# One pass of a hybrid attention and Fourier layer: a head's loads are issued at TensorE's last output of the head before it in the same buffer, half of its values in mid-head, and kept keys are turned and copied earlier in a step

### What is the reference?

```python
N_HEADS_GLA, HEAD_DK, HEAD_DV = 4, 128, 256

def _gla_scan(q, k, v, g, s0):
    # o_t = q_t^T S_t, S_t = diag(exp(g_t)) S_{t-1} + k_t v_t^T   (chunked)
    ...
    scores = jnp.where(mask, jnp.einsum('bnihd,bnjhd->bnhij', q_dec, k_inv), 0.0)
    o_intra = jnp.einsum('bnhij,bnjhe->bnihe', scores, vc)
    d_state = jnp.einsum('bnjhd,bnjhe->bnhde', k_to_end, vc)
    ...
    o_inter = jnp.einsum('bnihd,bnhde->bnihe', q_dec, s_prev)
    ...

o_f, s_f = _gla_scan(q, k, v, g_f, s_f0)
o_b, s_b = _gla_scan(q[:, ::-1], k[:, ::-1], v[:, ::-1], g_b[:, ::-1], s_b0)
o = (o_f + o_b[:, ::-1]).astype(x.dtype)
o = _rmsnorm(o, gla_norm_g).reshape(B, T, GLA_VDIM) * jax.nn.silu(gate_a)
```

### What does the change do?

At the fourth block of head h SyncE now waits for the ninth output of head h and issues the loads of nine of the value chunks of head h+2. At the fifth block it waits for the last output of head h and issues the loads of keys, remaining values and queries of head h+2 (for h = 2: those of `uf`), and only then waits for the gated block and issues its store. The gates' load (for h = 2: that of `tab_e_raw`) follows that store. Within a step, TensorE turns the first kept key ahead of the output and the others right behind it, and ScalarE copies the first ahead of the square and the others behind it.

```diff
--- before.py
+++ after.py
@@ -202,6 +202,9 @@
 
         KEPT_PLACES = [*range(LT - 1, 0, -1), NT - 1, LT]
         KEPT_STEP = (4, 4, 5, 5, 6, 6, *range(7, NT))
+
+
+        V_FIRST = 9
 
         def chunk_at(head, x):
             return x if head % 2 == 0 else (LT if x < LT else LT + NT) - 1 - x
@@ -729,42 +732,70 @@
             for n in (n_v, n_v + 1):
                 sp.wait_ge(s_ost[n % 2], 16 * stored_before(n + 2))
 
-            def load_head(head):
+            def load_values(head, a, z):
+                sp.dma_start(v_ld[head % 2][:, a:z, :], v_dram[head, :, a:z]).then_inc(s_vl[head % 2], 16)
+
+            def load_first_values(head):
+
+                load_values(head, *((0, V_FIRST) if head % 2 == 0 else (LT - V_FIRST, LT)))
+
+            def load_keys(head):
+
                 n, d = head % 2, kept_way(head)
-                if head:
-                    sp.dma_start(kk[n][:, d, :], qk_dec[4 + head, :, d]).then_inc(s_kl[n], 16)
-                for a, z in (((12, 16), (0, 12), (16, NT)) if head == 0 else ((0, NT),)):
-                    sp.dma_start(v_ld[n][:, a:z, :], v_dram[head, :, a:z]).then_inc(s_v12 if a == 12 else s_vl[n], 16)
-                    if a == 12:
-                        store_pair(LAST)
+                sp.dma_start(kk[n][:, d, :], qk_dec[4 + head, :, d]).then_inc(s_kl[n], 16)
+                if head % 2 == 0:
+                    load_values(head, V_FIRST, NT)
+                else:
+                    load_values(head, 0, LT - V_FIRST)
+                    load_values(head, LT, NT)
+                load_queries(head)
+
+            def load_queries(head):
+                n, d = head % 2, kept_way(head)
                 sp.dma_start(kk[n][:, 1 - d, :], qk_dec[4 + head, :, 1 - d]).then_inc(s_ql[n], 16)
                 sp.dma_start(qd[n][:, :, :], qk_dec[head]).then_inc(s_ql[n], 16)
-                sp.dma_start(ga_ld[n][:, :, :], ga_dram[2 * head:2 * head + 2].rearrange("e p n -> p e n")).then_inc(s_gl[n], 16)
+
+            def load_gates(head):
+                sp.dma_start(ga_ld[head % 2][:, :, :], ga_dram[2 * head:2 * head + 2].rearrange("e p n -> p e n")
+                             ).then_inc(s_gl[head % 2], 16)
 
             def store_state(head, d):
                 sp.dma_start(io[("new_fwd", "new_bwd")[d]][head], fin[:, head % 2, d, :]).then_inc(s_fst, 16)
 
-            load_head(0)
+            sp.dma_start(v_ld[0][:, 12:16, :], v_dram[0, :, 12:16]).then_inc(s_v12, 16)
+            store_pair(LAST)
+            load_values(0, 0, 12)
+            load_values(0, 16, NT)
+            load_queries(0)
+            load_gates(0)
             for n in range(2):
                 sp.wait_ge(s_ost[n], 16 * stored_before(LAST + 1 + (LAST + 1 + n) % 2))
             sp.wait_ge(s_ql[0], 32)
-            load_head(1)
+            load_keys(1)
+            load_first_values(1)
+            load_gates(1)
             sp.wait_ge(s_pu, NKEPT)
             store_state(0, kept_way(0))
             for head in range(HEADS):
-                if head:
-                    sp.wait_ge(s_gt, NT * head)
-                    if head + 1 < HEADS:
-                        load_head(head + 1)
-                    else:
-                        for g in range(GROUPS):
-                            sp.dma_start(uf[:, g, :], u_dram[g]).then_inc(s_big[g], 16)
-                        sp.dma_start(tab_e_raw[:, :, :, :], io["tab_e"]).then_inc(s_tab_e, 16)
                 for b in range(NB):
                     t0, n = head_tokens(head, b)
+                    if b == 3 and head + 2 < HEADS:
+                        sp.wait_ge(s_o, NT * head + V_FIRST)
+                        load_first_values(head + 2)
+                    if b == NB - 1 and head + 2 <= HEADS:
+                        sp.wait_ge(s_o, NT * head + NT)
+                        if head + 2 < HEADS:
+                            load_keys(head + 2)
+                        else:
+                            for g in range(GROUPS):
+                                sp.dma_start(uf[:, g, :], u_dram[g]).then_inc(s_big[g], 16)
                     sp.wait_ge(s_gt, NT * head + BLOCKS[b][0] // P + n // P)
                     sp.dma_start(og_dram[2 * head:2 * head + 2, :, t0:t0 + n].rearrange("e p n -> p e n"),
                                  og[:, b % 2, :, 0:n]).then_inc(s_ogst[b % 2], 16)
+                if head + 2 < HEADS:
+                    load_gates(head + 2)
+                elif head + 2 == HEADS:
+                    sp.dma_start(tab_e_raw[:, :, :, :], io["tab_e"]).then_inc(s_tab_e, 16)
                 sp.wait_ge(s_pu, STEP_TERMS[NT * head + NT - 1].stop)
                 store_state(head, 1 - kept_way(head))
                 if head + 1 < HEADS:
@@ -1317,13 +1348,15 @@
                     k_out(run + 1)
                 if s + 1 < len(STEPS):
                     scale_queries(s + 1)
+                if others:
+                    k_out(others[0] + 1)
                 o = bank[2 + s % 2][:, 0:DV]
                 if s:
                     act.wait_ge(s_on, s)
                 act.wait_ge(s_o, s + 1)
                 act.activation(junk2[:, :], o, ACT.Square, accum_out=rms[:, 0:1]).then_inc(s_sq2, 1)
-                if others:
-                    k_out(others[0] + 1)
+                for g in others[1:]:
+                    k_out(g + 1)
                 act.wait_ge(s_sq2, s + 1)
                 act.activation(rms[:, 1:2], rms[:, 0:1], ACT.Ln, scale=1.0 / DV, bias=EPS).then_inc(s_ln2, 1)
                 act.wait_ge(s_ln2, s + 1)
@@ -1332,8 +1365,6 @@
                     act.wait_ge(s_ot, s - 1)
                 act.wait_ge(s_rs2, s + 1)
                 act.activation(on[:, s % 2, :], o, ACT.Copy, scale=rms[:, 1:2]).then_inc(s_on, 1)
-                for g in others[1:]:
-                    k_out(g + 1)
 
             act.wait_ge(s_tab_e, 16)
             act.activation(tab_e[0][:, :, :, :], tab_e_raw[:, :, :, :], ACT.Copy).then_inc(s_pwh, 1)
@@ -2077,7 +2108,7 @@
                 elif g == 4:
                     pe.wait_ge(s_vl[0], 32)
                 elif kind == "kept" and x == KEPT_PLACES[0]:
-                    pe.wait_ge(s_vl[head % 2], 16 * (head // 2 + 1) + (16 if head % 2 == 0 else 0))
+                    pe.wait_ge(s_vl[head % 2], 48 * (head // 2 + 1) if head % 2 else 32 * (head // 2 + 1))
                 if g > 1:
                     pe.wait_ge(s_pu, g - 1)
                 pe.wait_ge(s_kin, g + 1)
@@ -2141,14 +2172,16 @@
                     scores(s + 1)
                 if run is not None:
                     state_term(run)
-                output(s)
                 for g in others[:1]:
                     turn(g + 1)
+                output(s)
+                for g in others[1:]:
+                    turn(g + 1)
+                for g in others[:1]:
                     state_term(g)
                 if s:
                     turn_output(s - 1)
                 for g in others[1:]:
-                    turn(g + 1)
                     state_term(g)
 
             pe.wait_ge(s_cb, NT * HEADS)
```

### What does the profiler show before the change?

How to read it: one execution, slowest core, us unless ns; L and a number is a source line. 1 busy time by engine, 2 the same in 40 slices (tenths; PEclk the granted TensorE clock), 3 DMA queues, 4 the chain that set the end, 5 groups by cost and what they waited for, 6 DMA issues and landing times.

```text
span 2010.2 us, 30170 instructions
## 1 busy us (share of the span) xinstructions
PE 1948.9 (97%) x10585; PEld 1781.4 (89%) x10585; DVE 1001.7 (50%) x1854; ACT 884.0 (44%) x1905; POOL 576.7 (29%) x643
## 2 busy tenths in 40 slices
PE   7899999999999999999999989999999999999997
PEld 2899999999999999999999787778888888898886
DVE  3778787783444434544444226556675422333333
ACT  3555667753445564344554226556743001112222
POOL 0236643233333312433440000000941032331122
PEclk9899999999999999999999999999999999999999
DMA  6578778767878887677888766543547666664333
GB/s 276 199 262 288 280 289 309 291 242 251 280 257 282 272 299 257 219 267 270 262 275 303 265 246 283 231 190 118 201 153 264 223 211 215 210 207 163 129 125 126
DMA packets 164523, 476.90 MB, mean 237 GB/s; under 512 B 14432, under 2 KB 51738, under 8 KB 155804
## 3 DMA queue, kind: packets, MB, share of 16 engines
q1 hardware_dynamic: 150556, 424.70, 61.3%
q10 hardware_dynamic: 13824, 50.34, 6.3%
HBM read 310.34 MB, written 155.20 MB: 232 GB/s over the span
## 4 chain that ended last, share of the span: by engine, by line
PE 72%; DMA 2%; POOL 2%; DVE 1%; ACT 1%; issue 1%; SPq 0%; POOLq 0%; ACTq 0%; DVEq 0%
PE bank L1989 33%; PE bank L2286 10%; PE bank L2238 10%; PE bank L2251 5%; PE bank L2084 3%; PE bank L2117 3%; DMA v_ld<-v_dram 2%; PE bank L2095 1%; PE bank L2180 1%; PE bank L2106 1%; POOL h_lo L939 1%; PE bank L2071 1%; DMA x_st<-in_x 1%; PE bank L1926 1%; PE bank L2013 1%
## 5 line engine op out<-in xcount | busy, mean ns | idle before, releaser
L1989 PE MATMUL bank<-h_hi,w_op 128*128 128x384 f32 x4032 | 1055.7, 337 | 12.5 <-DVE h_lo L1486 5.6
L1989 PEld LDWEIGHTS bank<-h_hi,w_op 128*128 128x128 f32 x4032 | 733.0, 188 | 16.3 <-issue 14.8
L1989 PE MATMUL bank<-h_lo,w_op 128*128 128x384 f32 x2016 | 675.5, 335 | 0.0
L1989 PEld LDWEIGHTS bank<-h_lo,w_op 128*128 128x128 f32 x2016 | 380.2, 189 | 0.0
L1480 DVE TENSOR_TENSOR w_op<-w_raw,w_op 128x512 fp32r<-128x512 f32 x240 | 185.2, 773 | 124.4 <-ACT w_op L1112 120.8
L1112 ACT ACTIVATE w_op<-w_raw 128x512 fp32r<-128x512 f32 x240 | 150.1, 627 | 161.3 <-PE bank L1989 153.7
L964 POOL TENSOR_TENSOR decs<-decs,qk_s 128x192 f32<-128x192 f32 x192 | 122.0, 672 | 334.2 <-ACT decs L1186 334.0
L2286 PE MATMUL bank<-in_a,pwa 128*128 128x512 f32 (+1 forms) x960 | 197.3, 368 | 0.0
L2286 PEld LDWEIGHTS bank<-in_a,pwa 128*128 128x128 f32 x960 | 167.3, 189 | 29.9
L2238 PE MATMUL bank<-ow,me_hi 128*128 128x512 f32 x576 | 177.4, 389 | 0.0
L1535 DVE TENSOR_TENSOR outs<-bank,u 128x384 f32<-128x384 f32 x180 | 99.5, 553 | 117.6 <-PE bank L1989 116.8
(11 more groups left out here) (222 smaller groups left out, 2649.3 us busy)
## 6 DMA issues: line engine op xcount, KB each, us to landing
w_op<-wt_dram SPq DMA_DIRECT2D x192, 512.0 KB, 5.6
wt_dram<-w_op ACTq DMA_DIRECT2D x96, 512.0 KB, 4.4
w_raw<-in_w_in SPq DMA_DIRECT2D x48, 768.0 KB, 6.2
w_raw<-in_w_in SPq DMA_DIRECT2D x24, 1024.0 KB, 7.0
qk_dec<-decs SPq DMA_DIRECT2D x48, 384.0 KB, 6.5
mg_dram<-outs SPq DMA_DIRECT2D x24, 768.0 KB, 6.7
swap<-qk_s SPq DMA_DIRECT2D x48, 192.0 KB, 5.7
v_dram<-outs SPq DMA_DIRECT2D x24, 384.0 KB, 4.8
```

Source lines behind the costliest of these rows:

```text
L1989: ins = pe.matmul(bnk, w_op[slot][:, part, k, :], h[:, j, k, :], start=(first and k == 0 and part == 0 and h is h_hi), stop=(k == HK - 1 a ...
```

### How long did it take before?

| | |
|---|---|
| time, median of 3 runs | 2009.95 us (2008.83 to 2014.47) |
| the profiled execution | 2011.98 us, span 2010.2 us |
| TensorE busy | 1948.9 us, 97% of the span |
| VectorE, ScalarE, GpSimd busy | 1001.7, 884.0, 576.7 us |
| granted TensorE clock, mean | 0.989 |
| the stage of the heads | about 1206 to 1445 us of the span |
| TensorE busy there, 1206-1270, 1270-1330, 1330-1390, 1390-1445 | 62.71 of 64, 55.35 of 60, 54.71 of 60, 51.51 of 55 us |
| TensorE's waits there for values and keys | values 7.0 us in 3 waits, the longest 4.0; keys 1.3 us in 2, the longest 0.9 |

### What was predicted before the run?

TensorE was taken to bound the stage of the heads. Stalls of 26 us less 8 us of saved waits gave plus 18, the clock 3 more, earlier turns 1 back at most: 2030 us expected, range 2016 to 2042.

### What happened to the run time?

Run time went up by 1.7%.

| | before | after |
|---|---|---|
| time, median | 2009.39 us (2003.78 to 2014.47, 4 runs) | 2042.99 us (2040.81 to 2044.24, 4 runs) |
| ratio, 95% interval | | 1.0167 [1.0138, 1.0195] |
| span of the profiled execution | 2010.2 us | 2041.3 us |
| granted clock, mean | 0.989 | 0.982 |

The kernel became 33.6 us slower, which the interval sets clear of the scatter; 20 us had been forecast, and the time lies just above the range (2042 us).

What follows compares the result with a forecast made beforehand.

Steps and rivals of the forecast that it cites:

- which wait would grow: At a change of head, VectorE's first gated chunk, already idle 1.78 us for the last block's store, waits longer for it.
- three changes of head would pay: TensorE stalls about 10 us at each of the first two changes of head and about 6 us at the third.
- the stall itself: TensorE waiting at changes of head for VectorE's gate, held up by the small store behind loads: 26 us in sum.
- The slack: First change of head: loads start near 1269.3, at the last output; TensorE had turned the next output at 1277.28.
- The savings: TensorE's waits for values (2.83 and 4.0 us) and keys (1.3 us) at changes of head go away, 8 us.
- The clock: After stalls TensorE's clock falls to 1.2 GHz; longer stalls, three in place of two, add an estimated 3 us.
- The turns: Turning kept keys earlier within TensorE's steps gives 1 us at most, since few steps show a gap.
- The way to the other side: Small stores overtake or share engines with queued loads, so the stall stays under TensorE's slack: 1999 us; faster had 0.08.

### Why was the prediction right in its direction and wrong in its size?

**The main cause.** The fifth store of a head, 256 KB, is issued after 5.9 MB of loads in the changed kernel (keys, values and queries of a later head), and the first gate of the next head can't write its buffer until it has landed. At the first change of head it landed 15.1 us after its issue; VectorE stood idle 14.0 us for it and TensorE 11.7 us for VectorE. TensorE's idle time was 11.9 us at the second change, and 8.1 us at the third, behind 4.7 MB. With nothing but the store put back ahead of the loads, the kernel took 2008.45 us in place of 2042.99: 34.5 us, against a loss of 33.6. Its ratio to the kernel before was 1.0006, with an interval of 0.9996 to 1.0017, so the whole loss was gone within the scatter. That is no proof that nothing else was lost: the saved waits and the wait for values inside head 0, both told below, nearly cancel in that kernel.

**Right: which wait would grow, and that three changes of head would pay.** The kernel before already showed VectorE idle 1.78 us until this store landed, so the store had no slack to give. The prediction read that from one bracket of the timeline, and expected a late landing because a 0.5 MB store had taken 13.8 us behind loads.

**Mis-sized: the stall itself.** The prediction had 10, 10 and 6 us, 26 in all; the trace has 11.7, 11.9 and 8.1, 31.6 in all. The slack was right: 7.9 us from the first load's issue until TensorE needed the gate, 8.0 forecast. The loads were slower. The forecast took 1.2 MB off the 7.1 MB of before at 0.43 MB per us and expected the last query byte 16.7 us after the first issue; it landed after 18.2. At the third change the store alone took 11.4 us from its issue.

**The step that failed: a load that the sum left out.** The forecast took TensorE to stand idle only where heads change, and summed up only these places. The edit also reordered head 1's own loads, at the start: nine of its value chunks, which the kernel before loaded ahead of the queries, now stand behind 3.5 MB of keys and queries, and TensorE waits for all values before its first product for head 1, in the fifth step of head 0. This load took 21.0 us to land and TensorE stood idle 7.5 us for it. With these chunks ahead of the queries and nothing else changed, the kernel took 2033.28 us, 9.7 us less. By the ratios to the kernel before (1.0167 and 1.0127) it is 8 us. That term is the largest part of the 13 us between forecast and result; in the rest, stalls 5.6 us longer and savings larger than forecast pull against each other.

**The savings: right in kind, small in the sum.** The forecast let 8 us of waits go. The steps in which they lay, the fifth to eighth of heads 1 and 2, went from 43.6 to 30.4 us. In the kernel with nothing but the new order of turns they took 36.1 us, and with the whole change and both faults mended (the store ahead of the loads, head 1's values ahead of its queries) 29.1 us; so some 7 us go to the order, which the forecast had at 1 us at most, and some 7 to the early loads, waits and clock together. With both faults mended the kernel took 1999.52 us, 0.9964 of before, and no wait for values was left at a change of head. In the kernel with nothing but the new order of turns there were still two, of 2.4 and 2.8 us. So it is the loads that take them away: half of the values come in mid-head, and the rest starts 5.3 us behind the start of the last output, where that had been 7.4 us in the kernel before and 6.3 us with the new order alone, as it no longer stands behind the stores of the states. What each of the two is worth was not told apart. Releasing the loads at TensorE's last output was not needed for that: in this mended kernel the loads start behind the store, at 1272.4 us, when the last output had begun at 1267.1.

**The clock.** After each stall the trace shows a granted clock of 0.50 (1.2 GHz) for some 4 us, and four products of 0.61 us take 1.06. The same fall follows the wait for values inside head 0 (0.50 for 4 us). The steps of the three stalls and those right behind them are 38.7 us longer than in the kernel with the store first, for 31.6 us of idle time; the other 7 us are put down to the clock, as products at 0.50 take longer. The forecast had an estimated 3 us for it, over the kernel before, which had two such falls of its own (a granted clock of 0.60 for 3 us at the first change of head and of 0.50 for 4 us at the second), so the two figures do not differ by the whole 4 us. The Trainium skill, page "TensorE: Matmul & The Clock Gate", section "Part 1: The HAM clock gate (the "warmup" mystery)", states that an idle array falls back to 1.2 GHz and gets 2.4 GHz again with activity; the rows agree, with 0.50 behind 11.5 us of idle time and 0.97 some 4 us later.

**The turns.** Forecast at 1 us of gain at most. Alone on the kernel before, the new order gave 2009.34 us, a ratio of 0.9996 with an interval of 0.9984 to 1.0008: nothing that can be told. Steps with one kept key cost 0.16 us more, where TensorE now waits for ScalarE's copy (28 waits, 6.1 us in all, where there had been 6 and 1.7 us), and those with two cost 0.75 us less. In its profiled execution the heads took 221.5 us from the first output to the last, 4.9 less than before, but the parts ahead and behind took 2.2 and 3.0 us more; whether those are scatter or belong to the order stays open.

**The way to the other side.** The prediction named stores that overtake loads or share the engines with them, with 1999 us. Issued by ScalarE on another queue, with the loads as early, the store did share the engines with them, packet for packet (98 of its 1 KB packets against 100 of 12.7 KB on average in 3 us), landed after 14.6 us, and the kernel took 2041.83 us. So sharing was no rescue here, where one side's packets were a dozen times larger. Of the 14.6 us, 10.2 went by in these turns; 3.6 passed before the store's first packet, for a reason that stays open. The Trainium skill, page "DMA: Bandwidth & Descriptors", section "Queues, rings and completion order", states that SyncE's and ScalarE's queues are rings on the same 16 engines and that each engine goes round between them by packets. The counts above agree that turns were taken. The page puts a packet at typically 9 to 17 descriptors; in this trace the turns went packet by packet of the profile, 1 KB (one row of the store's 256 tokens) on one side and 9 or 18 KB on the other, and for this case the measurement decides.

**Given back.** Behind the heads the changed kernel was 4.0 us shorter (566.4 us from the last output to the end, 570.4 before). The two other kernels that issue `uf` ahead of the store show the same (566.0 with the store on ScalarE's queue, 566.6 with head 1's values ahead of its queries), and the two that store first have 569.5 and 569.0. That points to `uf` landing sooner in relation to the heads' end, which was not tried alone.

### What carries over to other kernels?

Before loads are released earlier, list what is issued behind them, and for each small store ask who waits for its buffer: here 256 KB behind 5.9 MB cost more than all waits that the early loads could save. A second queue did not help, as small packets took turns with large ones; issuing the store first did. And follow an edit to every place that uses the changed helper, the first use too: here head 1's values have no head before them in whose middle they could be loaded, and they ended up behind its queries.

### What did the runs show of the hardware?

- A 256 KB store issued on ScalarE's queue while SyncE's queue moved the 5.9 MB of loads took 14.6 us, against 15.1 us on SyncE's own queue behind them and 2.2 us when it was issued ahead of them, each at the first change of head.
- In the shared time the two queues moved packets one for one: 98 and 100 in 3 us, with 0.10 and 1.27 MB. The store's first packet moved 3.6 us after its issue.
